# GpSimd issues a row's gather only after the row four places ahead of it has landed

**Trace summary.** One profiled execution on the slowest core, in us unless ns is written; L12 is line 12 of the kernel. 1 busy time (PEld: TensorE's weight loads), 2 busy tenths in 40 slices (PEclk: granted clock), 3 DMA queues, 4 the chain that ended last, 5 costly groups with the idle time before them and its releaser, 6 DMA issues. The chain is left out here.

```text
span 1735.4 us, 17575 instructions
## 1 busy us (share of the span) xinstructions
PE 1336.4 (77%) x5274; PEld 760.6 (44%) x5274; DVE 1420.6 (82%) x3427; ACT 384.1 (22%) x933; POOL 1134.2 (65%) x1046
## 2 busy tenths in 40 slices
PE   6979689777888487877887858967888837765658
PEld 6667554345465253344554444434545412221213
DVE  7876999998778789998767898998877897687663
ACT  2422221322211221322121112222211112101000
POOL 2000776777765877477757777577777777777773
PEclk9979899989998799989999989989999969989899
DMA  7347999999999999899999999999999999999997
GB/s 235 134 146 231 387 403 378 408 381 343 409 403 399 402 385 405 330 344 354 381 393 403 402 406 405 387 370 358 397 405 402 409 410 409 409 409 410 409 410 312
DMA packets 204722, 640.90 MB, mean 369 GB/s; under 512 B 18602, under 2 KB 35860, under 8 KB 204628
## 3 DMA queue, kind: packets, MB, share of 16 engines
q0 software_dynamic: 147920, 538.25, 79.7%
q1 hardware_dynamic: 56172, 100.96, 16.2%
q10 hardware_dynamic: 536, 0.57, 0.1%
HBM read 638.65 MB, written 1.05 MB: 369 GB/s over the span
## 5 line engine op out<-in xcount | busy, mean ns | idle before, releaser
L614 POOL DMA_INDIRECT arena<-in_peer_u_dram,expert x512 | 559.3, 1092 | 348.6 <-DVE expert L1768 147.9
L614 POOL DMA_INDIRECT arena<-in_peer_v_dram,expert x512 | 565.3, 1104 | 219.3 <-issue 132.1
L2393 PE MATMUL bank<-arena,diag 128*128 128x512 f32 x768 | 436.6, 652 | 250.1 <-DMA arena<-in_peer_v_dram,expert 175.8
L1806 DVE SCALAR_TENSOR_TENSOR arena<-arena,normed 128x1024 f32<-128x1024 f32 x364 | 435.0, 1225 | 68.5 <-DMA arena<-in_peer_u_dram,expert 63.6
L2394 PE MATMUL bank<-arena,diag 128*128 128x512 f32 x768 | 418.2, 628 | 0.0
L2393 PEld LDWEIGHTS bank<-arena,diag 128*128 128x128 f32 x768 | 135.1, 201 | 463.3 <-issue 399.9
L2394 PEld LDWEIGHTS bank<-arena,diag 128*128 128x128 f32 x768 | 155.2, 202 | 201.7 <-issue 201.7
L1804 DVE SCALAR_TENSOR_TENSOR arena<-arena,bank 128x1024 f32<-128x1024 f32 x148 | 176.9, 1219 | 80.7 <-DMA arena<-in_peer_u_dram,expert 80.1
L1038 ACT ACTIVATE diag<-ident,weight 128x128 f32<-128x128 f32 x384 | 129.4, 391 | 212.0 <-DVE weight L1823 120.2
L1881 PE MATMUL bank<-h_cm,wring 128*128 128x128 f32 x1152 | 146.5, 290 | 26.8 <-DMA wring<-in_w_in_dram 8.9
L1881 PEld LDWEIGHTS bank<-h_cm,wring 128*128 128x128 f32 x1152 | 144.5, 206 | 38.8 <-issue 24.5
(11 more groups left out here) (443 smaller groups left out, 1547.4 us busy)
## 6 DMA issues: line engine op xcount, KB each, us to landing
wring<-in_w_in_dram SPq DMA_DIRECT2D x40, 1024.0 KB, 12.4
wring<-in_peer_w_q_dram SPq DMA_DIRECT2D x25, 1024.0 KB, 14.4
wring<-in_w_out_dram SPq DMA_DIRECT2D x16, 1024.0 KB, 9.3
arena<-in_peer_u_dram,expert POOLq DMA_INDIRECT x512, 12.4
arena<-in_peer_v_dram,expert POOLq DMA_INDIRECT x512, 14.1
arena<-in_peer_w_q_dram SPq DMA_DIRECT2D x7, 1024.0 KB, 10.8
wring<-in_w_in_dram SPq DMA_DIRECT2D x4, 512.0 KB, 13.9
x<-in_x_dram SPq DMA_DIRECT2D x2, 512.0 KB, 5.5
```

The lines of the kernel that those rows point to most:

```text
L614: nc.gpsimd.indirect_dma_start(out=rows[g % RING], out_offset=None, in_=tables[kind], in_offset=bass.IndirectOffsetOnAxis(ap=expert[:, n % ...
L1806: ins = stt(row, row, 1.0, hb, ALU.mult, ALU.mult, accum_out=dots[:, slot:slot + 1])
L2393: mm(bank[6][:, :], d, row[:, 0:512], start=first, stop=end)
```

**Starting point.**

| what | value |
|---|---|
| time of the runs | 1737.65 us (median of 3) |
| time of the profiled execution | 1737.29 us |
| span of its profile | 1735.4 us |
| first row's issue starts | 167.98 us |
| GpSimd (POOL) busy | 1134.2 us, 65% of the span |
| VectorE (DVE) busy | 1420.6 us, 82% |
| TensorE (PE) busy | 1336.4 us, 77% |
| bytes read from HBM | 638.65 MB, 369 GB/s with what is written over the span |
| median from issue to landing, rows of u and of v | 12.4 us and 14.1 us |
| TensorE idle for weights (lines 1881 and 1897) | 8.9 us and 7.4 us |

**Reference program.**

```python
SEQ = 256; D_MODEL = 1024; DEPTH = 2
PEER_HEADS = 8; N_KEYS = 128; PEER_TOPK = 16; PEER_TOKEN_BLOCK = 128

def block_fn(hb):                                   # hb: 128 tokens x 1024
    q = (hb @ w_q).reshape(PEER_TOKEN_BLOCK, PEER_HEADS, 2, PEER_KEY_DIM)
    s = jnp.einsum('thmd,hmkd->thmk', q, sub_keys).astype(jnp.float32)
    top_s, top_i = lax.top_k(s, PEER_TOPK)
    ...
    expert = jnp.take_along_axis(cand_i, best_pos, axis=-1)     # 8 x 16 experts per token
    gate = jax.nn.softmax(best_s, axis=-1)
    u_sel = jnp.take(u_tab, expert, axis=0)
    act = jax.nn.gelu(jnp.einsum('thkd,td->thk', u_sel, hb).astype(jnp.float32), approximate=False)
    v_sel = jnp.take(v_tab, expert, axis=0)
    return jnp.einsum('thk,thkd->td', (gate * act).astype(hb.dtype), v_sel)

# per layer: x = x + mixers(rms_norm(x)) @ w_out;  x = x + peer_ffn(rms_norm(x), ...)
```

**Modification.** GpSimd waits, ahead of each row from the fifth on, until the semaphore of the row four places ahead of it shows that row landed. The arena and the order of rows are unchanged, and so are the other waits of the issue.

```diff
@@ -41,6 +41,7 @@
 N_EXPERTS = NKEYS * NKEYS
 SLOTS = PEER_HEADS * TOPK
 RING = 16
+IN_FLIGHT = 4
 ROWS = 2 * SLOTS
 LEAD = 20
 WRING = 3
@@ -608,6 +609,8 @@
                     g = ROWS * n + q
                     if g >= RING:
                         row_used(pool, g - RING)
+                    if g >= IN_FLIGHT:
+                        row_gathered(pool, g - IN_FLIGHT)
                     for key, j in EARLY.items():
                         if j == g:
                             chunk_used(pool, *key)
```

**Effect.** New time over old: 1.1598, so slower.

The change makes the kernel slower: 2014.42 us, the median of 10 runs (2008.41 to 2025.2), against 1737.56 us for the kernel before (10 runs). The ratio is 1.1598 with a 95% interval of 1.1573 to 1.1622, or 277 us. That is in the direction of the forecast, and 139 us above the upper end of its range.

What follows compares the result with a forecast made beforehand. The prediction took the DMA engines to bound the kernel from 168 us on. 700 rows x 0.115 us = 80 us, less 18 us for room, gave 1737.65 + 62 = 1800 us, range 1742 to 1875 us.

Steps and rivals of the forecast that it cites:

- bound by its DMA engines: From 168 us on, DMA is busy throughout; most slices move 380 to 410 GB/s, the last unit about 409.
- the size of the loop: GpSimd's row issues: four rows per 5.6 us, or 1.40 us a row, 0.115 us above DMA's 1.285 us.
- rows beside weight loads: In the first three units, a weight load sharing the DMA engines fills what rows leave, so nothing is lost.
- 700 of the 1024 rows: Rows counted as alone, without a weight load beside them; at 0.115 us each they cost 80 us.
- 18 us off for room in the slices before: Slices of 330 to 385 GB/s have room in which a later row costs nothing; 18 us taken off.
- The forecast's own case for a time that is not slower: DMA stays full and TensorE's weight idle goes: about 1722 or 1738 us; chances 0.06 faster, 0.13 within 0.2%.
- A loop that closes in 5.1 us: Four rows per 5.1 us on GpSimd, 1.275 us a row, just enough to keep DMA full.
- weight loads with fewer row packets beside them would take away TensorE's 16 us of idle time for weights: Weight loads remove TensorE's 16 us idle, giving about 1722 us, or 1738 us if that idle was hidden.
- the wait costs GpSimd a fixed time at each row: Rival from the follow-up: cost on GpSimd whatever row is named; 1950 to 2015 us with eight in flight; no chance given.
- the DMA engines, with few rows queued, can do no more than the 322 GB/s seen here: Rival from the follow-up: shallow queues slow the DMA engines to some 322 GB/s, still the bound; no chance given.

**Why the prediction was right in direction and far too small.**

**The cause.** The kernel went from 1737.6 to 2014.4 us because the limit turns the issue of rows into a loop through the transfer's own latency. In the last of the four units of work, which has no weight loads beside it, a row lands 5.71 us after its issue starts with four in flight, GpSimd needs 0.83 us on average from that landing to the next issue, and four rows in 6.54 us are 1.635 us a row; the DMA engines took one every 1.276 us before. What shows it is the count alone: with the same wait and three, four, five and eight rows in flight the kernel took 2363.6, 2014.4, 1826.0 and 1748.1 us, against 1737.6 us without it. With eight rows, 8 x 1.276 = 10.2 us of transfers are at hand, more than the 6.5 us of the loop, and the DMA engines stay full (408 GB/s).

**Right: the kernel is bound by its DMA engines, and the change makes a loop that starves them.** As forecast, the last unit, which had held 409 GB/s, fell to 322 GB/s with the same bytes in all, and GpSimd waits 358 us for rows on their way.

**Wrong: the size of the loop.** The forecast took 5.6 us from one issue to the issue four rows later, 1.40 us a row, 0.115 us over the 1.285 us that it gave the DMA engines. Measured, it was 6.54 us, and 1.633 - 1.276 = 0.36 us a row in the last unit: three times as much. Two parts were short. The landing was 5.71 us with four rows in steady flow, although a row alone had taken 5.1 us. And the hand-over on GpSimd, from the landing to the next issue, which the 5.6 us was to hold too, is 0.76 us where GpSimd stood waiting for the landing. Of these, 0.50 us come with the way the wait is issued: the same engine started 0.26 us after a landing or a freed buffer where one wait stood in the issue instruction itself, and 0.76 us after the landing where the new wait stood ahead of it as an instruction of its own. As an estimate from these numbers, 0.50 / 4 = 0.125 us of the 0.36 us a row, or up to a third of the 277 us, would go with a kernel in which the landing's wait is the one in the issue; no such kernel was run. The error is so large in effect because only the part above 1.28 us a row costs anything: 0.94 us on a loop of 5.6 us is 17%, but it triples the excess.

By the Trainium skill (DMA: Bandwidth & Descriptors, section "Anatomy of one DMA — SWDGE (gpsimd) path") a transfer that GpSimd issues takes about 2.0 us and its bytes at 436 GB/s; as an estimate from that page this is 3.2 us for a row, 4.15 us with the 0.94 us of its issue, and with 0.76 us of hand-over 1.23 us a row for four, so the limit would cost nothing. The traces do not agree: from the start of the issue a row alone took 5.1 us; with three in flight a row also took 5.1 us and a transfer of half its bytes 3.6 us, so the second half adds 1.5 us, not the 0.6 us of that rate. The measurement decides.

**Half right: rows beside weight loads.** The forecast let a weight load fill what the rows leave, at no cost, and counted 700 of the 1024 rows outside such loads. While weight packets moved in the first three units (pauses under 1 us counted in; 473 us, 482 before), the DMA engines indeed still made 385 GB/s together, where they had made 397. But the loop held GpSimd back there too: the kernel before issued 279 rows in that time and moved the bytes of 232, so 47 rows were left to land after the loads; the changed kernel issued 203 and moved 212. Between the loads the engines then made 309 GB/s in place of 379, and a row took 1.71 us of them, by the bytes moved, in place of 1.39. That is 0.32 us more a row, near the 0.36 us of the last unit, and 552 + 256 = 808 rows met one or the other, where the forecast counted 700. With 0.36 us for all of them the forecast's own sum, which takes 18 us off for room in the slices before, would have been 1737.65 + 808 x 0.36 - 18 = 2011 us, and 1972 us with its 700 rows: the size of the loop explains most of the miss, and the count of rows a smaller part. That 2011 us comes so near to 2014.4 us is partly luck. The last unit lost 79.1 us and not 256 x 0.36 = 92, since its last row landed 5.9 us after its issue and not 17.2; the first three lost 198.5 us and not 552 x 0.36 - 18 = 181.

**Wrong rivals.** The forecast's own case for a time that is not slower had two parts. A loop that closes in 5.1 us did not come about. That weight loads with fewer row packets beside them would take away TensorE's 16 us of idle time for weights did happen in small: that idle time went from 8.9 and 7.4 us to 6.1 and 5.0 us for the two matmul groups. Beside it, TensorE now waits 406 us for rows, in place of 175.8. That the wait costs GpSimd a fixed time at each row is refuted by the kernel with eight in flight, which has the same wait and is 0.6% slower than the kernel before; the 0.50 us above cost something only where GpSimd stands waiting for the landing. That the DMA engines, with few rows queued, can do no more than the 322 GB/s seen here is refuted by transfers of half a row (512 of the 1024 columns, one run each): with three of them in flight the limit set 1.48 us a row at 178 GB/s, where without a limit they came every 1.267 us.

**Left open.** Why a row alone needs 5.1 us, when its eight 4 KB packets per DMA engine take 159 ns each (1.27 us), was not tried. Nor was the kernel with the landing's wait in the issue instruction, which by the 0.26 us above should have the shorter loop.

**What to carry to other kernels.**

A cap on transfers in flight is free only while (transfers in flight) x (transfer time at full rate) is over the whole loop: issue to landing with that many in flight, plus the issuing engine's hand-over after the landing. Read the first from the rows with the queue nearly empty, take the hand-over as a term of its own, and leave room: here 6.54 / 1.276 = 5.1 rows was the edge on paper, five rows cost 5.0%, and eight still 0.6%. Most of both costs lay in the three units with weight loads (77 of 89 us with five rows, all of it with eight): a cap also takes away rows that were issued ahead beside a load and kept the engines fed after it, 47 over all loads without a cap, 27 with eight in flight, 2 with five. Long landing times in a full queue (15.3 us here) are the queue's length and no fault to mend: shortening them to 5.7 us made the kernel 16% slower.

**What was not expected of the hardware.**

GpSimd started its next issue 0.76 us after the landing it waited for, at the median in the last unit of every kernel in which the wait bound. This goes with the wait that stands as an instruction of its own ahead of the issue: the issues of rows 5 to 10 of the changed kernel, which had that one wait and carried it themselves, started 0.26 us after the landing, and those of the kernel before 0.26 us after a buffer was given back. An issue with two waits is dearer by 0.50 us when the one ahead of it ends last. VectorE started 0.03 us after a row's landing in the chain of before (landed at 1436.68 us, started at 1436.71 us).

The DMA busy share is not a rate. It reads 0.91 at 322 GB/s, 0.82 at 267 GB/s and, for half rows without a limit, 0.71 at 207 GB/s, where 1.03 goes with 408 GB/s. The median packet stays at 159 to 162 ns, but the mean rises from 163 ns (before, last unit) to 185 ns (four in flight) and 223 ns (half rows, no limit), since some packets are recorded as much longer when the engines are not kept full (the longest hundredth begins at 172 ns before and at 809 ns with four in flight); why was not tried. A share of 0.9 does not show that the DMA engines are the bound.

TensorE's mean granted clock in the last unit, a mix of its levels of 1.2 and 2.4 GHz, was 0.81 with four rows in flight and 0.76 with three, where it was 0.89 before; it was busy for 59%, 55% and 62% of those stretches. Its matmuls with the rows took 721 ns in place of 652 ns on average over the whole run of the changed kernel. It waited 406 us for rows, and GpSimd waited less for buffers than before, so no part of the 277 us is put down to this.
